# FFN down projection as a separate stage with Strassen's product of quarters, and two PSUM bank sets for the up pairs

### What is the reference?

```python
D_MODEL = 1024; SEQ = 1024; DEPTH = 2; D_FF = 2816

def conv_ffn(h, w_up, conv_w, conv_b, w_down):
    u = h @ w_up                              # 1024 -> 2 x 2816
    y = conv_b
    for j in range(3):                        # causal, over positions
        y = y + conv_w[j] * _shift(u, 2 - j)
    a, g = jnp.split(y, 2, axis=-1)
    return (jax.nn.silu(g) * a) @ w_down      # 2816 -> 1024

for i in range(DEPTH):
    h = h + mixer_i(rmsnorm(h, attn_norm_g[i])) @ w_out[i]
    h = h + conv_ffn(rmsnorm(h, ffn_norm_g[i]), w_up[i], conv_w[i], conv_b[i], w_down[i])
```

### What was edited?

Up: the odd pairs use banks 4 to 7 and the even pairs 0 to 3, so the waits before a pair's first products look two pairs back. The weight ring has seven slots, so that slot m of a pair follows slot m of the pair before. VectorE makes the low parts of products 3 and 4 of each pair, GpSimd the others. Each activated block is written to DRAM (`kept`).

Down: after all 22 pairs of a layer, the activations are read back (11 groups of 2 blocks x 1024 positions) and the down projection runs as 77 jobs, seven products (P2, P1, then P7, P6, then P5, P4, then P3) for each of 11 groups. A job is 4 output blocks x 3 passes, 12 matmuls of 512 columns. Each of the seven accumulates over all groups in 4 banks; the pairs of products alternate between the two bank sets. Each job has its own weight and activation operand: ScalarE makes both high parts, GpSimd the weight's low part, VectorE the activation's low part and the sums and differences of quarters that P7, P6, P5, P4 and P3 need. The finished products are merged into XT by all three engines; GpSimd does 16 additions of 128x512 for this, 12 of them in a row. At the end of layer 0 half of the next norm's high and low parts is made within the P3 jobs, the squares and their sums move into the second mixer's phase, and its first four projection tiles run ahead of the norm's sum.

The diff is cut to its core:

```diff
+class Job:
+    def __init__(self, j):
+        self.j = j
+        if j < 6 * NGRP:
+            stage, n = divmod(j, 2 * NGRP)
+            self.k, y = divmod(n, 2)
+            self.name = (("P2", "P1"), ("P7", "P6"), ("P5", "P4"))[stage][y]
+            self.banks = 4 * y
+            self.a_slot = j % 8
+        else:
+            self.k = j - 6 * NGRP
+            self.name, self.banks = "P3", 0
+            self.a_slot = 4 + self.k % 4
+        self.w_slot = (j + SLOTS - 1) % SLOTS
+def job_of(name, k):
+    if name == "P3":
+        return 6 * NGRP + k
+    stage, y = {"P2": (0, 0), "P1": (0, 1), "P7": (1, 0), "P6": (1, 1), "P5": (2, 0), "P4": (2, 1)}[name]
+    return 2 * (NGRP * stage + k) + y
...
+        def wait_w_slot(eng, j):
+            if j < SLOTS:
+                eng.wait_ge(product_done, last.products((0, 2, 3, 4, 5, 6)[j] + 1))
+            else:
+                wait_job(eng, j - SLOTS)
...
+            def keep(it, p):
                 pair = Pair(it, p)
+                k = p // 2 if it is None else it + p // 2
+                to = kept[k, :, pair.j, :]
+                sp.wait_ge(gated, pair.done())
+                sp.dma_start(to, Y0[:, pair.j, :]).then_inc(a_out[pair.j], 16)
...
+            def load_a1(k):
+                if k == 0:
+                    sp.wait_ge(w_lo, before_last.low_of(6))
+                else:
+                    sp.wait_ge(product_done, last.products(3 if k <= 2 else 4 if k <= 4 else 6 if k <= 6 else 5))
+                wait_kept(k)
+                sp.dma_start(AR[k][:, :, first_half], kept[k, :, :, first_half]).then_inc(a_in[k], 16)
+            def load_a2(k):
+                sp.wait_ge(product_done, last.products(7))
+                sp.wait_ge(ad_hi, job_of("P1", k) + 1)
+                sp.dma_start(AR[k][:, :, second_half], kept[k, :, :, second_half]).then_inc(a_in[k], 16)
...
+            def down_high(j):
+                job = jobs[j]
+                if job.name in ("P2", "P4"):
+                    wait_loaded(act, j)
+                else:
+                    wait_w_slot(act, j)
+                if job.name == "P1":
+                    act.wait_ge(l11_in[job.k % 5], 16 * (job.k // 5 + 1))
+                made = {"P7": s3_made, "P6": s2_made, "P5": s1_made, "P3": s4_made}
+                if job.name in made:
+                    act.wait_ge(made[job.name], job.k + 1)
+                act.activation(WH[:, job.w_slot, :], w_source(job), ACT.Copy).then_inc(wd_hi, 1)
+                wait_a_slot(act, j)
+                if job.name in ("P2", "P1"):
+                    act.wait_ge(a_in[job.k], 16)
+                made = {"P7": t3_made, "P6": t2_made, "P5": t1_made, "P4": t4_made}
+                if job.name in made:
+                    act.wait_ge(made[job.name], job.k + 1)
+                act.activation(a_high(job), a_source(job), ACT.Copy).then_inc(ad_hi, 1)
+            def v_copy(to, j):
+                wait_job(act, j)
+                for b in range(4):
+                    act.activation(to[:, b, :], BANK[jobs[j].banks + b], ACT.Copy).then_inc(v_copied, 1)
...
+            halves = 0
+            for j in range(5, JOBS):
+                down_high(j)
+                if j == job_of("P1", NGRP - 1) + 5:
+                    for n in range(2):
+                        act.wait_ge(a_out[n], 16 * NGRP)
+                    v_copy(V, job_of("P1", NGRP - 1))
+                if j == job_of("P7", NGRP - 1) + 5:
+                    act.wait_ge(s2_made, NGRP)
+                    v_copy(V2, job_of("P7", NGRP - 1))
...
+            def down_low(j):
+                job = jobs[j]
+                pool.wait_ge(wd_hi, j + 1)
+                pool.tensor_tensor(WL[:, job.w_slot, :], w_source(job), WH[:, job.w_slot, :].bitcast(F32),
+                                   ALU.subtract).then_inc(wd_lo, 1)
+            def merge(x, v):
+                for b in range(4):
+                    pool.tensor_tensor(x[b], x[b], v[:, b, :], ALU.add).then_inc(merged_pool, 1)
...
+            for j in range(JOBS):
+                down_low(j)
+                if j == job_of("P1", NGRP - 1) + 9:
+                    pool.wait_ge(v_copied, 4)
+                    pool.wait_ge(merged, 4)
+                    merge(XT11, V)
+                if j == job_of("P6", NGRP - 1) + 9:
+                    pool.wait_ge(merged, 8)
+                    merge(XT12, V)
+                    pool.wait_ge(v2_made, 4)
+                    merge(XT21, V2)
+                    merge(XT22, V2)
...
-                n = (pair.slot + k) % SLOTS
-                pe.wait_ge(w_lo, pair.slots(k + 1))
+                n = pair.slot + k
+                pe.wait_ge(w_lo_dve if k in VECTOR_LOWS else w_lo, pair.low_of(k))
                 for b in range(4):
-                    for w, x in ((WH, XH[i]), (WL, XH[i]), (WH, XL[i])):
-                        mm = pe.matmul(BANK[bank], w[:, n, b * P:(b + 1) * P], x[:, b, :],
-                                       start=(first and b == 0 and w is WH and x is XH[i]),
-                                       stop=(b == 3 and x is XL[i]), skip_group_check=not first)
+                    for pass_, (w, x) in enumerate(((high(n), XH[i]), (low(n), XH[i]), (high(n), XL[i]))):
+                        mm = pe.matmul(BANK[4 * pair.j + bank], w[:, b * P:(b + 1) * P], x[:, b, :],
+                                       start=(first and b == 0 and pass_ == 0),
...
             def seven(pair):
-                pe.wait_ge(copied, pair.copies(0))
+                if pair.p > FIRST:
+                    pe.wait_ge(copied, pair.copies(-2))
                 product(pair, 0, 0, B11, True)
                 if pair.p > FIRST:
-                    pe.wait_ge(mixed, pair.mixes(0))
+                    pe.wait_ge(mixed, pair.mixes(-4))
+                else:
+                    pe.wait_ge(t_lo_dve, 8)
...
-            def lower(it, g):
-                n0 = down_slot(g)
-                pe.wait_ge(a_lo, turn(it, 2, 2 * (g + 1)))
-                for db in range(DB):
-                    h, b = divmod(db, DB // 2)
-                    if b == 0:
-                        pe.wait_ge(w_lo, turn(it, TURN, n0 + 2 * h + 2))
-                    pe.wait_ge(dn_free, turn(it, DB, g * DB + db + 1))
-                    for j in range(2):
-                        n = (n0 + 2 * h + j) % SLOTS
-                        _, ah, al = activations(2 * g + j)
-                        for w, x in ((WH, ah), (WH, al), (WL, ah)):
-                            for s in range(2):
-                                mm = pe.matmul(DN[db % 2][:, s * HALF:(s + 1) * HALF], w[:, n, b * P:(b + 1) * P],
-                                               x[:, s * HALF:(s + 1) * HALF],
-                                               start=(j == 0 and w is WH and x is ah),
-                                               stop=(j == 1 and w is WL))
-                    mm.then_inc(dn_ready, 1)
+            def job_block(job, b):
+                opens = job.k == 0 and job.name != "P3"
+                cols = slice(b * P, (b + 1) * P)
+                for pass_, (w, x) in enumerate(((WH, a_high(job)), (WL, a_high(job)), (WH, a_low(job)))):
+                    mm = pe.matmul(BANK[job.banks + b], w[:, job.w_slot, cols], x, start=(opens and pass_ == 0),
+                                   stop=(job.k == NGRP - 1 and pass_ == 2), skip_group_check=job.name == "P3")
...
+            TOGETHER = 3
+            for j in range(JOBS - TOGETHER):
+                wait_operands(j)
...
+                for b in range(4):
+                    mm = job_block(jobs[j], b)
+                mm.then_inc(product_done, 1)
+            wait_operands(JOBS - 1)
+            for b in range(4):
+                for j in range(JOBS - TOGETHER, JOBS):
+                    mm = job_block(jobs[j], b)
+                mm.then_inc(last_ready, 1)
...
+            def sums_of(job):
+                k = job.k
+                if job.name == "P7":
+                    r = RW[k % 3]
+                    dve.wait_ge(a_in[k], 32)
+                    dve.tensor_tensor(A12[k], A22[k], A12[k], ALU.subtract).then_inc(t3_made, 1)
+                    dve.wait_ge(r_in[k % 3], 32 * (k // 3 + 1))
+                    dve.tensor_tensor(r[0], L11[k][:], r[0], ALU.subtract).then_inc(s3_made, 1)
+                    dve.wait_ge(t3_made, k + 1)
+                    dve.tensor_tensor(A11[k], A12[k], A11[k], ALU.add).then_inc(t2_made, 1)
+                if job.name == "P6":
+                    r = RW[k % 3]
+                    dve.wait_ge(s3_made, k + 1)
+                    dve.wait_ge(ad_lo, job_of("P7", k) + 1)
+                    dve.tensor_tensor(A12[k], r[1], r[0], ALU.subtract).then_inc(s2_made, 1)
+                if job.name == "P5":
+                    dve.wait_ge(t2_made, k + 1)
+                    dve.tensor_tensor(A21[k], A11[k], A21[k], ALU.subtract).then_inc(t4_made, 1)
+                    dve.wait_ge(ad_lo, job_of("P6", k) + 1)
```

(187 more changed lines are left out.)

695 lines of the change are left out of this document (330 added, 365 removed).

### Where does the old version spend its time?

One profiled execution on the slowest core, in us unless ns is written; L12 is line 12 of the kernel. 1 busy time (PEld: TensorE's weight loads), 2 busy tenths in 40 slices (PEclk: granted clock), 3 DMA queues, 4 the chain that ended last, 5 costly groups with the idle time before them and its releaser, 6 DMA issues. The chain is left out here.

```text
span 2664.8 us, 40542 instructions
## 1 busy us (share of the span) xinstructions
PE 2582.7 (97%) x13950; PEld 2259.0 (85%) x13950; DVE 1574.6 (59%) x2710; ACT 1264.2 (47%) x2836; POOL 1518.6 (57%) x1153
## 2 busy tenths in 40 slices
PE   7899899999999999999999999999999999999999
PEld 6799788998878888888789999999877888888877
DVE  5898788753765655555641114656348565556656
ACT  5689566652443333333355556777325333333332
POOL 3034555322567777777854444556217777777773
PEclk9999899999999999999999999999999999999999
DMA  6000000110112111111131111333211111111102
GB/s 207 35 14 25 29 9 5 73 50 15 56 48 66 53 47 47 47 49 61 32 127 50 47 43 26 80 93 91 98 48 48 48 48 55 56 47 55 63 24 95
DMA packets 77503, 147.24 MB, mean 55 GB/s; under 512 B 8544, under 2 KB 45584, under 8 KB 75824
## 3 DMA queue, kind: packets, MB, share of 16 engines
q1 hardware_dynamic: 77360, 145.38, 17.1%
HBM read 122.22 MB, written 13.69 MB: 51 GB/s over the span
## 5 line engine op out<-in xcount | busy, mean ns | idle before, releaser
L1116 DVE TENSOR_TENSOR XT<-XT,banks 128x1024 f32<-128x1024 f32 x176 | 214.7, 1220 | 211.2 <-PE banks L1021 211.2
L849 POOL TENSOR_TENSOR WL<-WF,WH 128x512 fp32r<-128x512 f32 x164 | 248.0, 1524 | 14.1 <-ACT WH L675 14.1
L849 POOL TENSOR_TENSOR WL<-WRB,WH 128x512 fp32r<-128x512 f32 x108 | 173.5, 1622 | 143.4 <-ACT WH L669 140.1
L987 PE MATMUL banks<-XH,WH 128*128 128x512 f32 x608 | 237.6, 391 | 5.0 <-ACT U L699 5.0
L849 POOL TENSOR_TENSOR WL<-WR,WH 128x512 fp32r<-128x512 f32 x98 | 198.7, 2050 | 76.6 <-ACT WH L669 76.6
L987 PE MATMUL banks<-XH,WL 128*128 128x512 f32 x608 | 237.3, 390 | 0.0
L987 PE MATMUL banks<-XL,WH 128*128 128x512 f32 x608 | 237.0, 390 | 0.0
L1021 PE MATMUL banks<-AH,WH 128*128 128x512 f32 x640 | 200.0, 393 | 6.1 <-DVE XT L1116 4.6
L1100 DVE SCALAR_TENSOR_TENSOR YG<-U,CONVW,YG 128x1023 f32<-128x1023 f32 x88 | 179.6, 2040 | 31.4 <-ACT YG L714 31.3
L1021 PE MATMUL banks<-AL,WH 128*128 128x512 f32 x640 | 197.4, 390 | 0.0
L1021 PE MATMUL banks<-AH,WL 128*128 128x512 f32 x640 | 197.1, 389 | 0.0
(11 more groups left out here) (451 smaller groups left out, 7605.8 us busy)
## 6 DMA issues: line engine op xcount, KB each, us to landing
WR<-in_up SPq DMA_DIRECT2D x44, 512.0 KB, 4.6
WRB<-in_up SPq DMA_DIRECT2D x44, 512.0 KB, 4.0
WF<-in_down SPq DMA_DIRECT2D x88, 256.0 KB, 2.6
HT<-HC SPq DMA_DIRECT2D x224, 64.0 KB, 2.0
QWR<-in_qkv SPq DMA_DIRECT2D x7, 1536.0 KB, 6.5
XT<-in_xT SPq DMA_DIRECT2D x16, 512.0 KB, 7.8
QWR1F<-in_qkv SPq DMA_DIRECT2D x4, 1536.0 KB, 6.3
spill<-XT SPq DMA_DIRECT2D x8, 512.0 KB, 11.2
```

What stands on the lines that cost most here:

```text
L849: pool.tensor_tensor(out_, src, hi.bitcast(F32), ALU.subtract).then_inc(signal, 1)
L987: mm = pe.matmul(BANK[bank], w[:, n, b * P:(b + 1) * P], x[:, b, :], start=(first and b == 0 and w is WH and x is XH[i]), stop=(b == 3 and ...
L1116: dve.tensor_tensor(c.XT[:, db, :], c.XT[:, db, :], DN[db % 2][:], ALU.add).then_inc(dn_free, 1)
```

### How fast was the old version?

| | before |
|---|---|
| device time, median of 3 (lowest to highest) | 2662.38 us (2661.25 to 2666.94) |
| span of the profiled execution | 2664.8 us |
| PE busy | 2582.7 us, 97% of the span, 13950 matmuls |
| DVE, POOL, ACT busy | 59%, 57%, 47% of the span |
| granted TensorE clock, mean | 0.992 of full speed |
| DMA | 147.24 MB, 55 GB/s on average |

### What was expected?

The prediction took TensorE to bound both FFN phases: 2662 us less 60 for fewer matmuls, plus 24 given back, less 4 at the second mixer's start and tail, made 2622, say 2620 us, range 2600 to 2645.

### What happened to the run time?

The edit cost 2.2% of the run time.

The changed kernel takes 2721.95 us (2716.43 to 2723.2), the kernel before 2663.54 us in the same comparison: ratio 1.0216, 95% interval 1.0201 to 1.023. It is 58 us slower. Its profiled execution has a span of 2720.7 us.

A forecast was written before the change was run, and what follows sets the result against it.

The forecast's parts named there:

- the price of the down stage: Down stages of both layers: stalls of VectorE, GpSimd, bank changes, start and reloads give back 24 us in all.
- 264 matmuls fewer, 60 us: Down projection: 924 matmuls a layer instead of 1056, 264 fewer in all at 0.2273 us, 60 us off TensorE.
- The up pairs keep TensorE's pace and the second bank set brings nothing: Up pairs: 19.1 us a pair, other engines fit in it; the second bank set removes hardly any waits, counted as nothing.
- The forecast's strongest way to a slower kernel: Up pairs: VectorE, crowded by GpSimd, makes 38 periods 20.4 us, not 19.1, adding 49 us; about 2670 us; slower 0.05.
- VectorE: six operations for P7 with P6 in the 5.44 us of the two jobs, 4 us of stalls a layer: Down stage: six 128x512 operations take 4.4 to 6.8 us against 5.46 us; 4 us of stalls a layer estimated.
- GpSimd's 12 merging additions: 5 us of stall a layer: Down stage: additions in a row and their neighbours take 21.8 us against six slots ahead, 16.4 us; 5 us stall a layer.
- Changes of bank set, start and reloads: 3 us a layer: Down stage: bank set changes, the stage's start and the last reloads cost perhaps 3 us a layer.
- 4 us from the second mixer's start and the tail, of 8 us lost there before: Second mixer's start and the kernel's tail: should win about 4 of the 8 us that they lose now.

### Why was the prediction wrong?

The measured time is 2721.95 us, 2.2% above before; the forecast was 2620 us, faster. The step that failed is the price of the down stage: the forecast compared each engine's work with the length of a job, left out the order in which the engines wait for each other, and gave back 24 us; it was 131 us. The main cause of the slower kernel: VectorE and GpSimd cannot make the operands of the new down stage and merge its results at TensorE's pace, and their fixed order makes them wait for each other and for ScalarE besides. The two down stages took 71 and 60 us more than their matmuls. With VectorE's sums moved one job ahead the kernel took 2674.8 us; with the bank handover also placed earlier 2676.8 us; with GpSimd's 12 merging additions a layer then cut to 8 columns 2640.8 us; with six of VectorE's eight sums a group cut as well 2619.0 us. So 47 us came back by order alone and 58 us more by leaving out elementwise work. Leaving it out also shortens the chains of waits, so the second figure is not purely the amount of work. That 2619.0 us lies near the forecast is no support for it: this kernel leaves out work that the change needs.

- *264 matmuls fewer, 60 us.* Right. 13950 became 13686, and the distance at full clock is 0.2267 us.
- *The up pairs keep TensorE's pace and the second bank set brings nothing.* The pace is right: 443 matmuls in 100 us, with no wait above 2.2 us. But the up pairs lost some 15 us less than before in the two layers together, which the forecast put at nothing; no run tells whether the second bank set saved it. The forecast's strongest way to a slower kernel, VectorE too slow in the up pairs, did not happen; the loss came from the down stage.
- *VectorE: six operations for P7 with P6 in the 5.44 us of the two jobs, 4 us of stalls a layer.* This step failed first. It left out the order. In the changed kernel the rounding waits for VectorE's sum, VectorE's low part waits for the rounding, and VectorE stands still in between: 7.3 us for P7 with P6, which cost 9 us in ten late jobs and let every later step start late. Even when it hardly waits, six operations take 6.0 us, because an operation of 0.68 us takes 1.36 to 1.8 us when GpSimd works at the same time. The forecast had a range of 4.4 to 6.8 us for the six, so it held the 6.0 us, but it priced them near the middle, and whatever exceeds 5.44 us counts 11 times.
- *GpSimd's 12 merging additions: 5 us of stall a layer.* Mis-sized, and by the stock, not by GpSimd. The additions and the low part behind them took 21.1 us, where the forecast had 21.8 us. But when they began TensorE had operands for only 9.0 us more, not the 16.4 us of six slots. The stall was 15 us, slow clock included. Leaving them out gave 18 us a layer back, in a kernel where the stall at this place had grown to 20.3 us for one job.
- *Changes of bank set, start and reloads: 3 us a layer.* Failed, and the largest item: 8 us, 14 us and 11 us at the three changes of products in the first layer. The work that empties a set stood behind operands that VectorE and ScalarE had not reached. But this was the same shortage at another place: with this work moved three jobs ahead the waits went elsewhere and the time stayed (2674.8 to 2676.8 us).
- *The last P3 jobs of the first layer.* Left out: 12 us, where VectorE also makes the next norm's operands and a sum comes every 4.57 us in place of 2.72 us.
- *Nothing for the clock.* Left out: behind each of the five waits of 5.2 us and more the granted clock was 0.50, and the next 12 matmuls took 4.2 to 5.4 us in place of 2.72 us. That is some 12 of the 71 us in the first layer; they are part of the items above.
- *4 us from the second mixer's start and the tail, of 8 us lost there before.* About right, though the trace rows cited for it show only the start, as a wait of 5.3 us. Between the last matmul of the first FFN and the first of the second mixer 5.7 us became 1.5 us; after the last matmul of all 4.6 us became 3.6 us. The second mixer as a whole is 7.8 us longer. No run tested why, but it does not come with the change as such: with the sums ahead it took 623.6 us, with GpSimd's additions also left out 621.0 us, against 621.7 us before.

### What carries over to other kernels?

Fewer matmuls help only if the engines that feed them keep pace: before trading matmuls for elementwise work, price each operation with both engines working (here an operation of 0.68 us took 1.36 to 1.8 us behind or between GpSimd's) and compare the sum with TensorE's time for the same job. Then follow the circle of waits between in-order engines and put what another engine waits for at least one job ahead. Count the stock of operands at the place where an engine turns to other work, not the number of slots. When a moved operation only moves the stall and leaves the time, look whether an engine is full (here VectorE, busy 47.27 of 48 us); if it is, stop moving and remove work.

### What did the runs show of the hardware?

- A VectorE addition or subtraction of 128x512 with both inputs in SBUF takes 0.68 us alone, 1.36 us when a GpSimd subtraction of 1.29 us starts 0.48 us before it, and 1.74 to 1.78 us in a row of GpSimd operations. The GpSimd subtractions slow too, from 1.29 us to 1.69 us each, when such VectorE operations run beside them:

```profile
1291.06 6.76 POOL L1021 TENSOR_TENSOR WL<-WF,WH 128x512 fp32r<-128x512 f32 x4
```

- VectorE additions with one input in PSUM were not slowed: in the kernel with sums ahead four of them took 2.47 us together (0.62 us each), and the first two ran while GpSimd finished two low parts.

```profile
1241.77 2.47 DVE L1373 TENSOR_TENSOR VA<-VA,banks 128x512 f32<-128x512 f32 x4
```

```profile
1240.01 2.98 POOL L1021 TENSOR_TENSOR WL<-WF,WH 128x512 fp32r<-128x512 f32 x2 [2.55 <-ACT WH L860]
```

- Behind waits of TensorE of 5.2 to 11.9 us the granted clock was 0.50 and the next matmul came 0.43 us after the one before, in place of 0.2267 us; behind waits of 0.4 to 1.2 us it stayed at full speed.
